# Weights copied to bfloat16 in DRAM ahead of use, and loaded in pieces over two queues, in a two-layer encoder

### What is the reference?

```python
def hybrid_layer(x, w_in, ..., w_fourier_proj, w_delta_proj, w_out, ..., w_up, w_down, ...):
    proj = einsum("bld,de->ble", x, w_in)              # 1024 x 4624
    u_f, qkv, beta_l, decay_l, z, gates = split(proj)   # 512, 1536, 8, 8, 512, 2048
    y_a = fourier_mix(u_f) @ w_fourier_proj             # DFT over positions and channels
    y_b = gated_delta_branch(qkv, ..., z, ...) @ w_delta_proj   # conv, chunked two-way scan
    gate_a, gate_b = split(sigmoid(gates))
    mix = (gate_a * y_a + gate_b * y_b) @ w_out
    x = layer_norm(ALPHA * x + mix)
    ff = square(relu(x @ w_up)) @ w_down                # 1024 x 4096, 4096 x 1024
    return layer_norm(ALPHA * x + ff)
```

### Which lines change?

Twelve DRAM tensors are added, a bfloat16 copy of each weight of each layer. `convert_weights` fills them with DRAM to DRAM DMAs on GpSimd's queue: columns 0 to 511 of layer 0's `w_in` before phase 0, the rest of `w_in` and the three projections after it, `w_up` and `w_dn` after phase A; layer 1's first and second part before B2 of layer 0, its third before C1 of layer 0. All weight loads read the copies. Those of A, B1 and B3 move to SyncE's queue; those of C1 and C2 are divided between both queues and have a buffer name for each piece, and each matmul waits for its own piece.

```diff
+        W16 = lambda name, shape: [nc.dram_tensor("%s_%d" % (name, l_), list(shape), BF16, kind="Internal").ap() for l_ in range(2)]
+        self.w_in16 = W16("w_in16", [D, 4624])
...
+            self.convert_weights(0, 0)
             self.phase0()
+            self.convert_weights(0, 1)
             for l in range(self.nlayers):
                 last = (l == 1)
                 if self.upto >= 1:
                     self.phaseA(l)
+                    if l == 0:
+                        self.convert_weights(0, 2)
                 if self.upto >= 2:
                     self.phaseB1(l)
                 if self.upto >= 3:
+                    if l == 0 and self.nlayers > 1:
+                        self.convert_weights(1, 0)
+                        self.convert_weights(1, 1)
                     self.phaseB2(l)
                 if self.upto >= 4:
                     self.phaseB3(l)
                 if self.upto >= 5:
+                    if l == 0 and self.nlayers > 1:
+                        self.convert_weights(1, 2)
                     self.phaseC1(l)
...
+    def convert_weights(self, l, part):
+        IN_PIECES = [512, 1024, 1536, 2048, 2064, 2576, 3088, 3600, 4112]
+        v = lambda ap2: ap2.rearrange("(p a) n -> p (a n)", p=128)
+        if part == 0:
+            self.DMA('pool', self.w_in16[l][:, 0:512], self.w_in[l, :, 0:512], wr=[self.buf("cv_in%d_0" % l)])
+        elif part == 1:
+            bi = Buf("cv_in%d" % l)
+            for a_ in IN_PIECES:
+                self.B["cv_in%d_%d" % (l, a_)] = bi
+            self.DMA('pool', self.w_in16[l][:, 512:4624], self.w_in[l, :, 512:4624], wr=[bi])
+            self.DMA('pool', v(self.w_fp16[l][:, :]), v(self.w_fp[l, :, :]), wr=[self.buf("cv_fp%d" % l)])
+            self.DMA('pool', v(self.w_dp16[l][:, :]), v(self.w_dp[l, :, :]), wr=[self.buf("cv_dp%d" % l)])
+            self.DMA('pool', v(self.w_out16[l][:, :]), v(self.w_out[l, :, :]), wr=[self.buf("cv_out%d" % l)])
+        else:
+            bu = Buf("cv_up%d" % l)
+            bd = Buf("cv_dn%d" % l)
+            for c in range(8):
+                self.B["cv_up%d_%d" % (l, c)] = bu
+            for c in range(4):
+                self.B["cv_dn%d_%d" % (l, c)] = bd
+            self.DMA('pool', v(self.w_up16[l][:, :]), v(self.w_up[l, :, :]), wr=[bu])
+            self.DMA('pool', v(self.w_dn16[l][:, :]), v(self.w_dn[l, :, :]), wr=[bd])
...
-                self.DMA('pool', wuf[:], self.w_in[l, :, 0:512].rearrange("(k p) n -> p k n", p=128), wr=[WB])
+                self.DMA('sp', wuf[:], self.w_in16[l][:, 0:512].rearrange("(k p) n -> p k n", p=128), rd=[self.buf("cv_in%d_0" % l)], wr=[WB])
...
-                self.DMA('pool', wq[:, :, c * 512:(c + 1) * 512], self.w_in[l, :, 512 + c * 512:1024 + c * 512].rearrange("(k p) n -> p k n", p=128), wr=[WB])
+                self.DMA('sp', wq[:, :, c * 512:(c + 1) * 512], self.w_in16[l][:, 512 + c * 512:1024 + c * 512].rearrange("(k p) n -> p k n", p=128), rd=[self.buf("cv_in%d_%d" % (l, 512 + c * 512))], wr=[WB])
             wbd, _ = self.sb(es, "b_wbd", [128, 8, 16], BF16)
-            self.DMA('pool', wbd[:], self.w_in[l, :, 2048:2064].rearrange("(k p) n -> p k n", p=128), wr=[WB])
+            self.DMA('sp', wbd[:], self.w_in16[l][:, 2048:2064].rearrange("(k p) n -> p k n", p=128), rd=[self.buf("cv_in%d_2048" % l)], wr=[WB])
...
-            self.DMA('pool', wz[:], self.w_in[l, :, 2064:2576].rearrange("(k p) n -> p k n", p=128), wr=[WB])
+            self.DMA('sp', wz[:], self.w_in16[l][:, 2064:2576].rearrange("(k p) n -> p k n", p=128), rd=[self.buf("cv_in%d_2064" % l)], wr=[WB])
...
-            for c in range(4):
-                self.DMA('pool', wg[:, :, c * 512:(c + 1) * 512], self.w_in[l, :, 2576 + c * 512:2576 + (c + 1) * 512].rearrange("(k p) n -> p k n", p=128), wr=[WB])
-            wfp, _ = self.sb(es, "c_wfp", [128, 4, D], BF16)
-            wdp, _ = self.sb(es, "c_wdp", [128, 4, D], BF16)
-            wo, _ = self.sb(es, "c_wo", [128, 8, D], BF16)
-            self.DMA('pool', wfp[:], self.w_fp[l, :, :].rearrange("(k p) n -> p k n", p=128), wr=[WB])
-            self.DMA('pool', wdp[:], self.w_dp[l, :, :].rearrange("(k p) n -> p k n", p=128), wr=[WB])
-            self.DMA('pool', wo[:], self.w_out[l, :, :].rearrange("(k p) n -> p k n", p=128), wr=[WB])
+            wfp, WFB = self.sb(es, "c_wfp", [128, 4, D], BF16)
+            wdp, WDPB = self.sb(es, "c_wdp", [128, 4, D], BF16)
+            wo, WOB = self.sb(es, "c_wo", [128, 8, D], BF16)
+            self.DMA('sp', wfp[:], self.w_fp16[l][:, :].rearrange("(k p) n -> p k n", p=128), rd=[self.buf("cv_fp%d" % l)], wr=[WFB])
+            self.DMA('pool', wdp[:], self.w_dp16[l][:, :].rearrange("(k p) n -> p k n", p=128), rd=[self.buf("cv_dp%d" % l)], wr=[WDPB])
+            WGB = [Buf("wg%d" % c) for c in range(4)]
+            for c in (0, 2, 1, 3):
+                self.DMA('sp' if c % 2 == 0 else 'pool', wg[:, :, c * 512:(c + 1) * 512], self.w_in16[l][:, 2576 + c * 512:2576 + (c + 1) * 512].rearrange("(k p) n -> p k n", p=128), rd=[self.buf("cv_in%d_%d" % (l, 2576 + c * 512))], wr=[WGB[c]])
+            self.DMA('sp', wo[:], self.w_out16[l][:, :].rearrange("(k p) n -> p k n", p=128), rd=[self.buf("cv_out%d" % l)], wr=[WOB])
...
-                        self.MM(pga[0][:, :gn], wg[:, k, fs], ht[:, k, :gn], start=(k == 0), stop=(k == 7), rd=[WB, HB], wr=[pga[1]])
+                        self.MM(pga[0][:, :gn], wg[:, k, fs], ht[:, k, :gn], start=(k == 0), stop=(k == 7), rd=[WGB[fc // 4], HB], wr=[pga[1]])
...
+            WUB = [Buf("wup%d" % c) for c in range(8)]
+            WDB = [Buf("wdn%d" % c) for c in range(4)]
             for c in range(8):
-                self.DMA('pool', wup[:, :, c * 512:(c + 1) * 512], self.w_up[l, :, c * 512:(c + 1) * 512].rearrange("(k p) n -> p k n", p=128), wr=[WB])
+                self.DMA('pool' if c % 2 == 0 else 'sp', wup[:, :, c * 512:(c + 1) * 512], self.w_up16[l][:, c * 512:(c + 1) * 512].rearrange("(k p) n -> p k n", p=128), rd=[self.buf("cv_up%d_%d" % (l, c))], wr=[WUB[c]])
             for c in range(4):
-                self.DMA('pool', wdn[:, c * 8:(c + 1) * 8, :], self.w_dn[l, c * 1024:(c + 1) * 1024, :].rearrange("(k p) n -> p k n", p=128), wr=[WB])
+                self.DMA('pool' if c % 2 == 0 else 'sp', wdn[:, c * 8:(c + 1) * 8, :], self.w_dn16[l][c * 1024:(c + 1) * 1024, :].rearrange("(k p) n -> p k n", p=128), rd=[self.buf("cv_dn%d_%d" % (l, c))], wr=[WDB[c]])
...
-                        self.MM(pt[:, :gn], wup[:, k, fc * 128:(fc + 1) * 128], ht[:, k, :gn], start=(k == 0), stop=(k == 7), rd=[WB, HB], wr=[PBk])
+                        self.MM(pt[:, :gn], wup[:, k, fc * 128:(fc + 1) * 128], ht[:, k, :gn], start=(k == 0), stop=(k == 7), rd=[WUB[fc // 4], HB], wr=[PBk])
...
-                            self.MM(pmt[:m, :], aT[:, kc, s0:s0 + m], wdn[:, kc, half * 512:(half + 1) * 512], start=(kc == 0), stop=(kc == 31), rd=[ATBs[kc], WB], wr=[PMB])
+                            self.MM(pmt[:m, :], aT[:, kc, s0:s0 + m], wdn[:, kc, half * 512:(half + 1) * 512], start=(kc == 0), stop=(kc == 31), rd=[ATBs[kc], WDB[kc // 8]], wr=[PMB])
```

More of the change, by code:

```diff
@@ L209, in __init__ @@
         self.oacc_d = S("oacc_d", [128, NCH * 512], F32)
+        W16 = lambda name, shape: [nc.dram_tensor("%s_%d" % (name, l_), list(shape), BF16, kind="Internal").ap() for l_ in range(2)]
+        self.w_in16 = W16("w_in16", [D, 4624])
+        self.w_fp16 = W16("w_fp16", [512, D])
+        self.w_dp16 = W16("w_dp16", [512, D])
+        self.w_out16 = W16("w_out16", [D, D])
+        self.w_up16 = W16("w_up16", [D, 4096])
+        self.w_dn16 = W16("w_dn16", [4096, D])
         self.sc_d = S("sc_d", [128, 12 * NCH * 8], F32)
@@ L992, in phaseC1 @@
                     for c in range(4):
-                        self.MM(pya[0][:, :gn], wfp[:, c, fs], yf[:, c, :gn], start=(c == 0), stop=(c == 3), rd=[WB, YB], wr=[pya[1]])
+                        self.MM(pya[0][:, :gn], wfp[:, c, fs], yf[:, c, :gn], start=(c == 0), stop=(c == 3), rd=[WFB, YB], wr=[pya[1]])
                     for c in range(4):
-                        self.MM(pyb[0][:, :gn], wdp[:, c, fs], dn[:, c, :gn], start=(c == 0), stop=(c == 3), rd=[WB, DB], wr=[pyb[1]])
+                        self.MM(pyb[0][:, :gn], wdp[:, c, fs], dn[:, c, :gn], start=(c == 0), stop=(c == 3), rd=[WDPB, DB], wr=[pyb[1]])
                     for k in range(8):
-                        self.MM(pga[0][:, :gn], wg[:, k, fs], ht[:, k, :gn], start=(k == 0), stop=(k == 7), rd=[WB, HB], wr=[pga[1]])
+                        self.MM(pga[0][:, :gn], wg[:, k, fs], ht[:, k, :gn], start=(k == 0), stop=(k == 7), rd=[WGB[fc // 4], HB], wr=[pga[1]])
                     for k in range(8):
-                        self.MM(pgb[0][:, :gn], wg[:, k, 1024 + fc * 128:1024 + (fc + 1) * 128], ht[:, k, :gn], start=(k == 0), stop=(k == 7), rd=[WB, HB], wr=[pgb[1]])
```

(3 more changed lines are left out.)

### Where does the old version spend its time?

The page is one execution under the profiler, slowest core; times in us unless marked ns, Lnnn a source line. Parts: engine busy times, 40 slices in busy tenths (PEclk is TensorE's granted clock), DMA queues, the critical chain, the costliest instruction groups (busy, mean ns, idle before and its releaser), DMA issues.

```text
span 8619.4 us, 123729 instructions; the slowest of 8 cores (8483.3 to 8619.4 us)
## 1 busy us (share of the span) xinstructions
PE 5848.9 (68%) x40246; PEld 3500.0 (41%) x40816; DVE 2548.6 (30%) x4289; ACT 2241.7 (26%) x4828; POOL 2757.0 (32%) x2904
## 2 busy tenths in 40 slices
PE   2468767674367754989976785676535776299998
PEld 1224345553123323666643343555412332165554
DVE  4311356664223220111111144666522332011111
ACT  0101255553411111122110124555441111021111
POOL 6210333342023332444420132334302333144433
PEclk9879989997789977999987897999868887699877
DMA  4331211113422224111124121111143221511100
GB/s 153 115 105 34 83 41 39 37 36 111 103 72 80 69 75 78 50 55 45 48 63 123 35 77 46 35 40 35 62 136 72 88 81 50 100 38 39 43 33 26
DMA packets 464398, 571.39 MB, mean 66 GB/s; under 512 B 176976, under 2 KB 366192, under 8 KB 462752
## 3 DMA queue, kind: packets, MB, share of 16 engines
q1 hardware_dynamic: 373552, 354.13, 13.7%
q0 software_dynamic: 90224, 209.32, 9.3%
HBM read 436.53 MB, written 187.73 MB: 72 GB/s over the span
## 4 chain that ended last, share of the span: by engine, by line
PE 54%; DVE 11%; DMA 11%; issue 9%; POOL 8%; ACT 7%; DVEq 0%; ACTq 0%; POOLq 0%; SPq 0%
PE ps L224 51%; PE ps L227 2%; POOL c_r_u L248 2%; DMA f_wup_u<-w_up 2%; POOL f_r_u L248 2%; DVE d_MTb_r_c_u L239 1%; ACT e_junk_u L233 1%; DVE c_st_u L267 1%; DMA c_wg_u<-w_in 1%; ACT d_Mb_r_c_u L237 1%; DMA h_tm<-c_r_u 1%; DMA f_wdn_u<-w_dn 1%; DVE c_t_u L248 1%; DVE d_Tu_r_u L248 1%; POOL b_sq_u L248 1%
## 5 line engine op out<-in xcount | busy, mean ns | idle before, releaser
L224 PE MATMUL ps<-f_h_u,f_wup_u 128*128 128x256 bf16 (+1 forms) x8704 | 1016.3, 281 | 434.9 <-issue 315.3
L224 PEld LDWEIGHTS ps<-f_h_u,f_wup_u 128*128 128x128 bf16 x8704 | 859.1, 103 | 589.4 <-issue 449.8
L224 PE MATMUL ps<-f_wdn_u,f_aT_u 128*128 128x512 bf16 (+1 forms) x4128 | 952.9, 393 | 5.7
L248 POOL TENSOR_TENSOR f_aT_u<-f_a_u 128x256 bf16<-128x256 bf16 (+1 forms) x1088 | 635.4, 590 | 324.5 <-ACT f_a_u L231 302.0
L251 DVE SCALAR_TENSOR_TENSOR f_r_u<-f_hr_u,ps 128x512 f32<-128x512 f32 x132 | 90.7, 687 | 2087.5 <-PE ps L224 1888.6
L231 ACT ACTIVATE f_a_u<-ps 128x256 bf16<-128x256 f32 (+1 forms) x1088 | 398.3, 372 | 1063.0 <-PE ps L224 791.7
L224 PEld LDWEIGHTS ps<-f_wdn_u,f_aT_u 128*128 128x128 bf16 (+1 forms) x4224 | 422.9, 100 | 527.5 <-issue 142.2
L224 PE MATMUL ps<-c_wo_u,c_GT_u 128*128 128x512 bf16 (+1 forms) x1030 | 360.1, 509 | 239.4 <-DVE c_r_u L251 181.1
L224 PE MATMUL ps<-c_h_u,c_wg_u 128*128 128x512 bf16 (+1 forms) x2266 | 471.8, 357 | 2.0
L224 PE MATMUL ps<-b_h_u,b_wq_u 128*128 128x512 bf16 (+1 forms) x1696 | 344.2, 362 | 183.0 <-issue 109.2
L248 POOL TENSOR_TENSOR f_r_u<-f_r_u,f_g_u 128x1024 f32<-128x1024 f32 (+1 forms) x66 | 154.5, 2341 | 886.5 <-DVE f_r_u L245 886.5
(11 more groups left out here) (228 smaller groups left out, 10545.8 us busy)
## 6 DMA issues: line engine op xcount, KB each, us to landing
d_kq_r_u<-qkT_d SPq DMA_DIRECT2D x132, 256.0 KB, 2.9
d_kv_r_u<-kvtm_d SPq DMA_DIRECT2D x132, 256.0 KB, 2.6
c_hr_u<-h_tm SPq DMA_DIRECT2D x64, 512.0 KB, 3.7
h_tm<-c_r_u POOLq DMA_DIRECT2D x64, 512.0 KB, 3.4
f_hr_u<-h_tm SPq DMA_DIRECT2D x64, 512.0 KB, 3.5
a_ct_u<-dft SPq DMA_DIRECT2D x8, 2176.0 KB, 12.8
a_st_u<-dft POOLq DMA_DIRECT2D x8, 2176.0 KB, 12.7
oacc_d<-d_oacc_u SPq DMA_DIRECT2D x2, 8448.0 KB, 25.5
```

The source lines that it names most:

```text
L224: self.mk.op('pe', lambda e: e.matmul(out, lhsT=lhsT, rhs=rhs, start=start, stop=stop), reads=rd, writes=wr)
L248: self.mk.op(eng, lambda e: e.tensor_tensor(out=out, in0=in0, in1=in1, op=op), reads=rd, writes=wr)
```

### What were the times without the change?

| | |
|---|---|
| time, median of 2 runs | 8,682.21 us (8,558.18 to 8,806.24) |
| the profiled execution's own time | 8,621.03 us |
| its span, slowest core (all cores) | 8,619.4 us (8,483.3 to 8,619.4) |
| granted TensorE clock, mean of cores 0 and 6 | 0.859 and 0.872 |
| busy: PE, PEld, DVE, ACT, POOL | 5,848.9, 3,500.0, 2,548.6, 2,241.7, 2,757.0 us |
| chain that ended last | PE 54%, DVE 11%, DMA 11%, issue 9%, POOL 8%, ACT 7% |
| HBM read, written | 436.53 MB, 187.73 MB |
| DMA moved in all | 571.39 MB, mean 66 GB/s |

### Faster or slower?

Change in run time: +3.0%.

| | before | the change |
|---|---|---|
| time, median of all runs | 8,686.26 us (10 runs) | 8,989.51 us (11 runs) |
| ratio, 95% interval | | 1.0296 [1.0222, 1.037] |
| the profiled execution's own time | 8,621.03 us | 8,741.13 us |
| median span of a die's four cores, undisturbed dies (mean granted clock 0.864 or more, rounded) | 8,527 to 8,583 us, median 8,538 (25 dies) | 8,667 to 8,726 us, median 8,709 (12 dies) |

The change is slower. In many executions of either kernel one die or both had a lower granted clock (0.79 to 0.86), so the last row, which leaves those dies out, is the closest comparison: 171 us, 2.0%.

What follows compares the result with a forecast made beforehand. TensorE, the largest share of the chain of waits, was taken to stand still at stage heads until whole weight sets land. Net 180 + 55 + 15 - 65 = 185 us off 8,621 gave 8,435 us, range 8,290 to 8,590.

Steps and rivals of the forecast that it cites:

- 180 for the MLP (C2): MLP stage heads, twice: TensorE starts near 65 us instead of after 156 us without a matmul, 180 us back.
- 55 for the gate stage C1 of layer 1: Head of layer 1's gate and projection stage, about 93 us without a matmul: 55 us back.
- 15 for the rest: Convolution stage's head (87 us, mostly GpSimd's diagonal building) gives 10 us back, phase A of layer 1 gives 5.
- most of it hides under stages of 130 to 1,100 us: Writing 61 MB of bfloat16 copies, at the MLP loads' cast rate, mostly overlaps with the running stages.
- 65 us for all that the copies cost: Loss from the added copies: 35 us at layer 0's delta projection weights, 20 for phase A traffic, 10 the rest.
- The prediction's copy rate: Copies run at the MLP loads' cast rate, 8.4 million elements in 133 us.
- 20 us for this traffic: Layer 0, phase A: copy traffic against the phase's own loads costs 20 us.
- for all else: Copy costs beyond layer 0's delta projection wait and phase A traffic: 10 us.
- 35 us lost: Layer 0: last conversion, some 130 us, precedes delta projection's weights on the same queue; head about 130 instead of 93 us.
- The rival named: DRAM to DRAM casts at a quarter rate hold layer 0's barriers (phase A, gate stage): 9,050 us; any slowdown given 0.09.
- The change takes both away: Stage heads: removes the queue's float32 to bfloat16 cast and the one buffer name that makes pieces issue one by one.

### Why was the prediction wrong?

**The outcome.** The prediction took 185 us off the 8,621 us of the profiled execution and said 8,435. The change's profiled execution took 8,741 us, and over the dies with a mean granted clock of 0.864 or more ("undisturbed" below) the median span grew by 171 us, from 8,538 to 8,709.

**The main cause.** The change is slower because its copies run when TensorE waits for loads. The copies keep the DMA engines at least 96% busy for stretches of about 120 to 150 us. Four of these start at the head of a stage of layer 0: A (Fourier branch), B1 (q, k, v projection), B2 (scan) and C1 (gates and output projection). In A, B1 and C1 nothing can be computed until a load has landed; in B2 the scan's own loads came late, with one wait of 63 us. With the copies left out, and the weights read in the same shapes from another bfloat16 tensor, the profiled execution took 8,277 us against 8,741. Stage by stage the copies cost 109 us in A, 145 in B1, 84 in B2 and 142 in C1, 479 us in all.

**The gain was sized well.** The prediction gave 250 us: 180 for the MLP (C2), whose activations it rightly saw queued behind the weights (first matmul after 65 us; measured 70 and 74), 55 for the gate stage C1 of layer 1, 15 for the rest. Measured against before: 167, 41 and 22, 230 us.

**The step that failed** is "most of it hides under stages of 130 to 1,100 us", with 65 us for all that the copies cost. They cost 479 us against the kernel without them; against before, layer 0's four stages lost 403. The prediction's copy rate was nearly right: the MLP's 8.4 million elements took about 153 us, not 133. The error was to set the copy's length against the stage's length, as if a DMA off the compute engines cost nothing. What counts is what the stage's own loads need in that stretch. In A, 1 MB activation loads landed after 118.7 us (median, change) instead of 5.4:

```profile
w_in<-w_in POOLq DMA_DIRECT2D x1, 8224.0 KB, 90.8
a_h_u<-hT_d SPq DMA_DIRECT2D x2, 1024.0 KB, 118.7
w_out<-w_out POOLq DMA_DIRECT2D x1, 2048.0 KB, 123.6
```

The prediction had 20 us for this traffic, and A lost 95; for all else, B1 and B2 included, it had 10 us, and they lost 128 and 81, though a copy is issued right at both heads.

**C1 of layer 0** was seen, and under-sized: the delta projection's weights stand behind the copy on GpSimd's queue, 35 us lost. It was 99 us. The head grew from 91 to 188 us and not to 130. The weights that the prediction watched landed after 153 us; TensorE started some 30 us later still, because SyncE's loads were held too, which the prediction left out: one issue on SyncE's queue alone took 152 us, and the activations came behind it. With the copy cut into 1 KB packets SyncE's loads came in at 85 us of the head, and TensorE then waited 78 us for GpSimd's queue.

**The rival named**, as the strongest way to a slower kernel, was a cast at a quarter of the assumed rate that keeps barriers waiting, 9,050 us. The sign was right and the mechanism wrong: the casts ran at nearly the rate assumed.

**Two parts of the mechanism were tried.** The DMA engines gave both queues the same number of packets (1,093 and 1,091 in A), so a copy in 9 KB packets left SyncE's 1 KB packets a tenth of the bytes. Cutting the same copies to 1 KB packets returned about 155 us. The larger part is the place. Layer 1's 30 MB of copies, issued at the heads of B2 and C1 of layer 0, cost 225 us in large packets and 173 in 1 KB packets; in 1 KB packets and spread over the scan steps of B2 they cost about 7. That kernel was faster than before, ratio 0.981 [0.9765, 0.9849]; on another chip, with clocks of 0.80 to 0.85 on all dies but one, its ratio was 1.030, and that one die (0.877) had the same 8,350 us. Layer 0's copies stayed at the heads there and still cost 81 us in A and 54 in B1 against no copies. Spreading large packets wasn't tried.

**"The change takes both away"**, said of the cast and of the shared name, hid that the name was most of it. With separate names alone, and the casting loads of before, the undisturbed dies had a median span of 8,319 us against 8,538: 219 us. Bfloat16 copies and a second queue add 69 us to that (8,250) when their making is free. The prediction gave both one sum and did not ask what each was worth.

### What carries over to other kernels?

Before moving data "early", ask which loads are pending in that stretch and whether an engine stands waiting for them; in this kernel a background DMA cost least in the middle of a stage that doesn't stand waiting for loads, issued in pieces, with packets no larger than those of the loads that it meets. Don't put it ahead of urgent loads on the same queue. When a stage waits for a sequence of loads, look first whether a shared name makes each wait for the one before: separate names gave 2.6% here with no byte more.

### What did the runs show of the hardware?

Two queues that both had work were served packet for packet, not byte for byte: 1,093 to 1,091 with 9 KB against 1 KB, 282 to 282 with 31 KB against 1 KB, and 8,183 to 7,348 with 1 KB on both.

DRAM to DRAM copies that cast moved no more bytes with large packets than with small ones. In the window of phase A the large ones moved 10.25 MB in 92.2% of the DMA engines' time over 95 us, the 1 KB ones 8.29 MB in 68.5% over 105 us: by our estimate from these rows 117 and 115 GB/s (bytes written) if they had the engines alone. Whether the casting, the engines or DRAM, which eight cores used at once, sets that rate isn't shown.

At the head of C1 one issue on SyncE's queue took 152 us while a copy on the other queue had the engines; the three issues before it took under 1 us each.
